# Down-projection weights cast to HBM images one stage early, in a two-layer hybrid encoder on eight cores

## The chip, the cores and the metric

The kernel runs on the 8 cores of one Trainium2 chip. Each core has TensorE (PE, matrix products), VectorE (DVE), ScalarE (ACT), GpSimd (POOL), the queue engine SyncE (SP) and 16 DMA engines between HBM and the on-chip memory. The cores share nothing but HBM: each runs the same program on its own two prompt sequences and its own sample. The metric is the device time of the slowest core, in microseconds (us), for one launch.

## What is computed

One inference step of a two-layer encoder. Per layer, for the rows `x` of every sequence:

```
h = rmsnorm(x, g_mix);  z = h @ w_in                      # 2048 columns, split among four mixers
x = x + concat(attention, gated conv, gMLP, pooling) @ w_out
up = rmsnorm(x, g_ffn) @ w_up                              # 2 * 2816 columns
up = causal_dwconv3(up, ffn_past);  gate, val = split(up)
x = x + (silu(gate) * val) @ w_down                        # 2816 -> 1024
```

A final RMSNorm follows, and the rows that later steps need are returned as states. There are 16 prompts of 2048 rows and 8 samples of 32 rows. All inputs are float32; this kernel multiplies in bf16.

## The kernel before

**Tiling and stages.** A core has 8 units of 512 prompt rows (2 prompts, 4 units each) and one sample part of 32 rows. `CHAIN` lists the 16 pairs of unit and layer: units 0 and 1 in layer 0, then 0 and 1 in layer 1, then 2 and 3, and so on. The program is a pipeline of stages. In stage s the mixer half of pair s and the feed-forward half of pair s - 1 run interleaved; stage 0 has no feed-forward half, and stage 16 has no mixer half. The sample rides along with pairs 0 and 2 (`final_x`), so stages 0 and 2 have two mixer parts and stages 1 and 3 two feed-forward parts.

**Slots of a stage.** `program` calls `slot_up` for j = 0 to 21 (`NJ`, also `NUT`) and then `slot_down` for d = 0 to 15 (`NDT`). In `slot_up` the matmuls of one up-projection tile `wsF` (128 x 2048 bf16, 512 KB) run: 16 of 512 columns, and where there is a sample 16 of 32 columns, one slot later. In `slot_down` those of one down-projection tile (128 x 1408 bf16, 352 KB) run: 11 of 512 columns. Each engine walks through the same slots with its own class (`TensorE`, `ScalarE`, `VectorE`, `GpSimd`, `SyncE`), so the order of each queue is that of the calls in `slot_up` and `slot_down`. An engine stops at a semaphore wait, and all that is behind it in its queue waits too. That holds for DMA issues as well.

**Weights.** They lie in HBM as float32: `wm` for the mixer (12 tiles per layer), `wu` for the up-projection (22) and `wd` for the down-projection (16). Each is read as float32 once per layer, in the cast stages: the mixer's in stages 0 and 2, the feed-forward's in stages 1 and 3 (`cast(i)` is true for pairs 0 and 2). There GpSimd issues a DMA that casts to bf16 on the way into an on-chip buffer (`wsM` or `wsF`), and SyncE, once the tile has landed, stores the bf16 tile to an image in HBM (`im_m`, `im_u`, `im_d`). Every other stage loads the image instead, by a DMA from SyncE.

**The feed-forward ring.** `wF` has four buffers. Tile t of stage s takes the buffer of the tile four places before it. `f_load(s, t)` is called three slots ahead (`f_load(s, j + 3)`), in GpSimd's queue where the tile is cast (line 1489) and in SyncE's where it is loaded (line 1693). It first waits for what `f_free` lists: the matmuls on the old tile, and in a cast stage also the landing of the old tile's store (`f_st`). `f_store` (line 1702) is called in SyncE's queue after the matmuls' slot and waits for the tile's cast to land (`f_landed`). Across a stage boundary `f_load` goes on with the first tiles of the next stage: in slots d = 13, 14 and 15 tiles 0, 1 and 2 of stage s + 1. `m_load` does the same for the three mixer buffers `wM` (line 1674 in SyncE, 1474 in GpSimd), with stores on line 1681.

**Around stage starts.** At the start of a stage SyncE loads the rotary tables (line 1623) and, if the stage begins a new unit in layer 0, the input rows `x_p` into `io` (line 1614). TensorE turns these rows in slots j = 1 to 4 (`load_turn`, line 591). Stages 0, 1, 4, 5, 8, 9 and so on do this.

**Start of the program.** `setup` of GpSimd issues seven casts of `wm`, and `first_tiles` at j = 8 of stage 0 issues the small constants and the other five. Four of the twelve sit in the `wsF` buffers and five in `act` until stage 1 needs the room. The first three `wu` casts are issued in slots d = 2, 4 and 8 of stage 0.

Of the kernel before, what the change touches and what calls it, by code (L numbers as in the profile page):

```python
# [15 lines left out]
DEPTH = 2  # L16
# [4 lines left out]
HK = NJ // 2  # L21
# [3 lines left out]
NUT = NJ  # L25
NDT = 16
NFT = NUT + NDT
NST = 16
# [10 lines left out]
CHAIN = [(u, l) for g in range(4) for l in range(DEPTH) for u in (2 * g, 2 * g + 1)]  # L39
# [173 lines left out]
def final_x(i):  # L213
    return 1 if i in (0, 2) else 0


def cast(i):
    return i in (0, 2)


class Engine:


# [6 lines left out]
    setup = fin_turn = fin_sq = fin_rs = fin_y = load_turn = load = state_mix = state_ffn = state_out = state_save = norm_sq = norm_sum = norm_rs = norm_hn = tables = piece  # L230
    proj_q = proj_k = conv_h = conv_c = conv_b = proj_u = gelu_u = value = value_rs = value_ln = gate = pool_in = pool_mean = pool_out = piece
    scores = exps = softmax = turn = attend = back = history = out = up = up_tail = halo = down_first = down = piece
    first_tiles = m_load = f_load = f_store = m_store = io_load = end = piece

    def program(self):
        parts = self.c.parts
# [18 lines left out]
    def slot_up(self, s, j, mp, fp, op):  # L255
# [41 lines left out]
                self.norm_sq(p, "M", j - 4)  # L297
        if s == 0 and j == 8:
            self.first_tiles()
        if j == 9:  # L300
            self.norm_rs(main, "M")
        if 10 <= j < 14:
# [203 lines left out]
class Places(Engine):  # L506
# [16 lines left out]
    def norm_sq(self, p, kind, k):  # L523
        self.c.ring["sq"].add(kind, *p.id, k)
# [900 lines left out]
class GpSimd(Engine):  # L1425
# [54 lines left out]
    def f_load(self, s, t):  # L1480
        c = self.c
        s, t = (s + 1, t - NFT) if t >= NFT else (s, t)
        if s > NST or not cast(s - 1):
            return
        for w in c.f_free(s, t):
            self.e.wait_ge(*w)
        l = CHAIN[s - 1][1]
        src, n = (c.d["wu"][l * NUT + t], 2048) if t < NUT else (c.d["wd"][l * NDT + t - NUT], HK * 128)
        self.e.dma_start(out=c.f_tile(s, t)[:, 0:n], in_=src).then_inc(*c.f_sig(s, t).inc("f", s, t))

    def norm_sq(self, p, kind, k):
        e, s, n = self.e, self.s, p.n
# [99 lines left out]
class SyncE(Engine):  # L1592
# [90 lines left out]
    def f_load(self, s, t):  # L1683
        c = self.c
        s, t = (s + 1, t - NFT) if t >= NFT else (s, t)
        if s > NST or cast(s - 1):
            return
        for w in c.f_free(s, t):
            self.e.wait_ge(*w)
        self.e.wait_ge(*c.f_stored(s, t))  # L1690
        l = CHAIN[s - 1][1]
        src, n = (c.d["im_u"][l * NUT + t], 2048) if t < NUT else (c.d["im_d"][l * NDT + t - NUT], HK * 128)
        self.e.dma_start(out=c.f_tile(s, t)[:, 0:n], in_=src).then_inc(*c.f_sig(s, t).inc("f", s, t))

    def f_store(self, s, t):
        c = self.c
        if not cast(s - 1):
            return
        l = CHAIN[s - 1][1]
        dst, n = (c.d["im_u"][l * NUT + t], 2048) if t < NUT else (c.d["im_d"][l * NDT + t - NUT], HK * 128)  # L1700
        self.e.wait_ge(*c.f_landed(s, t))
        self.e.dma_start(out=dst, in_=c.f_tile(s, t)[:, 0:n]).then_inc(*c.f_st(s, t).inc("f", s, t))
# [26 lines left out]
class Context:  # L1729
# [95 lines left out]
    def f_tile(self, s, t):  # L1825
        return self.m["wF"][self.fat["f", s, t] % 4]

    def f_sig(self, s, t):
        return (self.s.fcast if cast(s - 1) else self.s.fload)[self.fat["f", s, t] % 4]

    def f_st(self, s, t):
        return self.s.fstore[self.fat["f", s, t] % 4]
# [3 lines left out]

    def f_stored(self, s, t):
        s0 = 1 if CHAIN[s - 1][1] == 0 else 3
        return self.f_st(s0, t).at("f", s0, t)

    def f_free(self, s, t):
        kind, i, k = self.fring[self.fat["f", s, t] - 4]
        if kind == "m":
            return [self.m_done(i, k), self.m_st(i, k).at("m", i, k)]
        y = (i - 1, final_x(i - 1))
        done = self.s.pe_ffn.at("up", *y, k, 1) if k < NUT else self.s.pe_ffn.at("dn", *y, k - NUT)
        return [done] + ([self.f_st(i, k).at("f", i, k)] if cast(i - 1) else [])

    def rope_before(self, name, p):

# [44 lines left out]
def emit(known):  # L1895
# [21 lines left out]
    with ExitStack() as es:  # L1917
# [69 lines left out]
        def signal(name, step=1):  # L1987
            s = Signal(es.enter_context(nc.semaphore(name)), step, None if known is None else known[len(table)])
            table.append(s)
            return s  # L1990

        def many(name, n):
            return [signal(f"{name}{i}", 16) for i in range(n)]

        s = Signals()
# [3 lines left out]
        s.pool_mix, s.pool_ffn, s.pool_norm, s.pool_fin = (signal(n) for n in ("poolmix", "poolffn", "poolnorm", "poolfin"))  # L1999
        s.mcast, s.mload, s.mstore = many("mcast", 3), many("mload", 3), many("mstore", 3)  # L2000
        s.fcast, s.fload, s.fstore = many("fcast", 4), many("fload", 4), many("fstore", 4)
        s.acast, s.astore = many("acast", 5), many("astore", 5)
        s.ld_io, s.ld_tab, s.st_y, s.st_stg = many("ldio", 4), many("ldtab", 2), many("sty", 2), many("ststg", 2)
        s.st_gv = signal("stgv", 16)
# [2 lines left out]
        c = Context(m, d, s)  # L2007
# [24 lines left out]
def build_program():  # L2032
    _, known = emit(None)
    return emit(known)[0]
# [45 lines left out]
```

## Time and profile before

| | |
|---|---|
| runs shown | 3049.47 and 3485.22 us, median 3267.34 us |
| profiled execution | 3046.64 us |
| span of the slowest core in it (core 4) | 3045.1 us (all cores: 3030.4 to 3045.1) |
| matmuls on PE | 2831.4 us busy, 93% of the span |
| DVE, ACT, POOL busy | 1914.1, 1580.8, 1455.0 us |
| mean DMA throughput | 156 GB/s |
| PE idle time put down to DMA of feed-forward tiles | a few us each, in stages 1 to 4 |
| stage starts on core 4 (first up matmul) | stage 1 at 148.2, stage 2 at 367.8, stage 3 at 587.1, stage 4 at 797.3, stage 5 at 983.5, stage 8 at 1504.7 us |

The profile is that of one execution, whose own time of 3046.64 us lies 2.8 us under the lower of the two runs shown; the other is far above it and so is the median. Busy time of PE is the time in which a matmul is in flight. "Idle before" is the time that an engine stood still before an instruction, with the instruction or DMA that ended it. All times in the rows are in us from the start of the span unless marked ns.

### The profile page before, as it was taken

To read this page: it belongs to the slowest core of one execution; us is meant where nothing else is said; L and a number is where in the kernel's file an instruction comes from. 1 tells how busy PE (TensorE), PEld (TensorE's weight loads), DVE (VectorE), ACT (ScalarE), POOL (GpSimd) and SP (SyncE) were. 2 spreads that over 40 slices of the span, in tenths; PEclk is the share of its full clock that TensorE was granted. 3 is DMA by queue.
4 is the path that set the end of the run, shared out by engine and by line. 5 is a ranking of instruction groups with operands and counts; after the bars stand their busy time and mean duration, and the time that the engine had idled before them with its cause. 6 is when DMAs were issued, how large, how long until landed. Compare 5 with 4: busy or idle time off the path is not lost.

```text
span 3045.1 us, 58140 instructions; the slowest of 8 cores (3030.4 to 3045.1 us)
## 1 busy us (share of the span) xinstructions
PE 2831.4 (93%) x15590; PEld 1338.5 (44%) x15590; DVE 1914.1 (63%) x4137; ACT 1580.8 (52%) x3371; POOL 1455.0 (48%) x1649
## 2 busy tenths in 40 slices
PE   5789888889999999999999999999999999999997
PEld 2344434334444444444444444444444444444443
DVE  3477466486484766757575675758476575757562
ACT  2465264365464746545464754546374654536462
POOL 1365364265363645545363544535264553626462
PEclk7799999999999999999999999999999999999998
DMA  9388754798745535354544645444454644444353
GB/s 187 104 198 195 167 169 116 173 193 194 210 147 151 180 122 166 127 157 140 161 163 126 199 134 158 138 148 143 145 183 129 197 137 149 135 148 140 114 173 112
DMA packets 157023, 474.04 MB, mean 156 GB/s; under 512 B 17880, under 2 KB 20390, under 8 KB 156582
## 3 DMA queue, kind: packets, MB, share of 16 engines
q1 hardware_dynamic: 141990, 422.74, 43.4%
q0 software_dynamic: 14720, 47.59, 10.3%
q8 instruction: 141, 2.31, 0.3%
q14 instruction: 172, 1.41, 0.2%
HBM read 452.71 MB, written 65.12 MB: 170 GB/s over the span
## 4 chain that ended last, share of the span: by engine, by line
PE 66%; DVE 9%; issue 8%; DMA 6%; ACT 5%; POOL 4%; DVEq 0%; SPq 0%; ACTq 0%; POOLq 0%
PE psb L813 25%; PE psb L845 16%; PE psb L652 9%; PE psb L794 7%; PE psb L689 2%; POOL sq L1438 2%; DVE cc L1396 1%; DMA y_p<-scr 1%; DMA im_d<-wsF 1%; POOL act L1438 1%; DVE ast L1327 1%; ACT Pn L860 1%; PE psb L638 1%; DVE cc L1392 1%; ACT cc L860 1%
## 5 line engine op out<-in xcount | busy, mean ns | idle before, releaser
L813 PE MATMUL psb<-hnF,wsF 128*128 128x512 bf16 x5376 | 1214.1, 382 | 29.0 <-DMA wsF<-im_u 10.4
L813 PEld LDWEIGHTS psb<-hnF,wsF 128*128 128x128 bf16 x5376 | 517.3, 98 | 659.6 <-issue 68.9
L860 ACT ACTIVATE cc<-psb,coltS 128x512 f32<-128x512 f32 x704 | 476.7, 688 | 567.6 <-PE psb L813 453.1
L845 PE MATMUL psb<-act,wsF 128*128 128x512 bf16 x2816 | 659.2, 382 | 11.0 <-DMA wsF<-wd 7.2
L1438 POOL TENSOR_TENSOR cc<-cc,ct 128x511 f32<-128x511 f32 x352 | 446.9, 1269 | 185.2 <-DVE fhalo L1402 117.7
L1438 POOL TENSOR_TENSOR act<-cc 128x512 bf16<-128x512 f32 x352 | 462.8, 1316 | 0.1
L845 PEld LDWEIGHTS psb<-act,wsF 128*128 128x128 bf16 x2816 | 264.9, 98 | 317.6 <-issue 27.5
L652 PE MATMUL psb<-hnM,wsM 128*128 128x512 bf16 x1608 | 379.9, 382 | 9.2 <-ACT stg L860 3.7
L1392 DVE SCALAR_TENSOR_TENSOR cc<-psb,coltS,cc 128x511 f32<-128x511 f32 x352 | 262.5, 746 | 190.4 <-ACT cc L860 190.1
L1396 DVE SCALAR_TENSOR_TENSOR cc<-psb,coltS,cc 128x510 f32<-128x510 f32 x352 | 261.3, 742 | 54.1 <-ACT ct L860 52.8
L1394 DVE SCALAR_TENSOR_TENSOR cc<-psb,coltS,cc 128x510 f32<-128x510 f32 x352 | 263.4, 748 | 37.7 <-DVE cc L1392 1.4
L1438 POOL TENSOR_TENSOR sq<-hnF 128x512 bf16<-128x512 f32 x64 | 80.8, 1266 | 400.1 <-ACT hnF L860 251.8
L652 PEld LDWEIGHTS psb<-hnM,wsM 128*128 128x128 bf16 x1608 | 155.6, 98 | 202.6 <-issue 25.6
L860 ACT ACTIVATE ct<-psb,coltS 128x511 f32<-128x511 f32 x352 | 239.8, 681 | 0.0
L1438 POOL TENSOR_TENSOR cc<-cc,hcon 128x4 f32<-128x4 f32 x264 | 54.0, 204 | 388.9 <-DVE fhalo L1402 388.4
L860 ACT ACTIVATE cc<-cc 128x512 f32<-128x512 f32 x352 | 221.6, 630 | 21.7 <-POOL cc L1438 21.2
L794 PE MATMUL psb<-mixT,wsM 128*128 128x512 bf16 x960 | 223.5, 381 | 9.7 <-DMA wsM<-wm 8.8
L1380 DVE TENSOR_TENSOR xT<-psb,xT 128x512 f32<-128x512 f32 x128 | 88.4, 692 | 210.2 <-PE psb L794 210.0
L1411 DVE TENSOR_TENSOR xT<-psb,xT 128x512 f32<-128x512 f32 x128 | 88.3, 690 | 183.6 <-PE psb L845 183.0
L860 ACT ACTIVATE hnF<-xT 128x512 f32<-128x512 f32 x128 | 78.4, 626 | 237.5 <-DVE xT L1380 219.6
L1438 POOL TENSOR_TENSOR scr<-pp 64x526 f32<-64x526 f32 (+3 forms) x54 | 52.4, 970 | 252.8 <-ACT ast L860 95.4
L794 PEld LDWEIGHTS psb<-mixT,wsM 128*128 128x128 bf16 x960 | 92.3, 98 | 125.2 <-issue 18.8
(231 smaller groups left out, 3214.5 us busy)
## 6 DMA issues: line engine op xcount, KB each, us to landing
wsF<-im_u SPq DMA_DIRECT2D x308, 512.0 KB, 4.1
wsM<-im_m SPq DMA_DIRECT2D x168, 512.0 KB, 4.2
wsF<-im_d SPq DMA_DIRECT2D x224, 352.0 KB, 3.0
wsF<-wu POOLq DMA_DIRECT2D x44, 512.0 KB, 8.5
im_u<-wsF SPq DMA_DIRECT2D x44, 512.0 KB, 8.5
y_p<-scr SPq DMA_DIRECT2D x64, 256.0 KB, 2.6
io<-x_p SPq DMA_DIRECT2D x56, 256.0 KB, 7.0
wsF<-wd POOLq DMA_DIRECT2D x32, 352.0 KB, 6.8
```

Of the source, the lines that this page charges most:

```text
L652: ins = e.matmul(b[:, 0:n], lhsT=wt[:, o:o + 128], rhs=p.hnM[:, k, 0:n], start=k == 0, stop=k == 7)
L689: ins = e.matmul(b[0:nt, 0:384], lhsT=h, rhs=w, start=k == 0, stop=k == 7)
L794: ins = e.matmul(b[:, 0:n], lhsT=wt[:, o:o + 128], rhs=p.mixT[:, k, 0:n], start=q == 0, stop=q == 7)
L813: ins = e.matmul(b[:, p.sm * h * 256:p.sm * h * 256 + n], lhsT=wt[:, o:o + 128], rhs=p.hnF[:, k, 0:n], start=k == 0, stop=k == 7)
L845: ins = e.matmul(b[:, 0:n], lhsT=wt[:, k * 128:(k + 1) * 128], rhs=p.act[:, half * HK + k, 0:n], start=half == 0 and k == 0, stop=half == ...
L860: return self.e.activation(out=out, in_=in_, func=func, **kw)
L1380: e.tensor_tensor(out=p.xT[:, c, 0:n], in0=self.ps("wo", *p.id, c)[:, 0:n], in1=p.xT[:, c, 0:n], op=ALU.add).then_inc(*s.dve_x.inc("wo", * ...
L1392: e.scalar_tensor_tensor(out=c[:, 0, 1:n], in0=b0[:, 0:n - 1], scalar=tap[:, 0, j, 1:2], in1=c[:, 0, 1:n], op0=ALU.mult, op1=ALU.add).then ...
L1394: e.scalar_tensor_tensor(out=c[:, 0, 2:n], in0=b0[:, 0:n - 2], scalar=tap[:, 0, j, 0:1], in1=c[:, 0, 2:n], op0=ALU.mult, op1=ALU.add).then ...
L1396: e.scalar_tensor_tensor(out=c[:, 1, 2:n], in0=b1[:, 0:n - 2], scalar=tap[:, 1, j, 0:1], in1=c[:, 1, 2:n], op0=ALU.mult, op1=ALU.add).then ...
L1411: e.tensor_tensor(out=p.xT[:, c, 0:n], in0=self.ps("dn", *p.id, c)[:, 0:n], in1=p.xT[:, c, 0:n], op=ALU.add).then_inc(*s.dve_x.inc("dn", * ...
L1438: return self.e.tensor_tensor(out=out, in0=a, in1=b, op=op)
```

## The change

The 16 down-projection tiles of each layer are no longer cast into `wsF`. GpSimd casts them from HBM to HBM, from `wd` into the image `im_d`, and SyncE loads the image into `wsF` in the cast stages as it does in all others. Layer 0's casts are issued in stage 0 at j = 8, behind the mixer casts of `first_tiles`; layer 1's in stage 2, one in each slot j = 0 to 15. Four tiles share one new semaphore (`ahead`), and a load waits until its four have landed (`f_stored`). The stores `im_d<-wsF` are gone. The up-projection tiles are handled as before.

```diff
+def ahead(t):
+    return t >= NUT
+
+
...
             self.first_tiles()
+            for t in range(NUT, NFT):
+                self.f_ahead(1, t)
+        if s == 2 and j < NDT:
+            self.f_ahead(3, NUT + j)
         if j == 9:
             self.norm_rs(main, "M")
...
     def f_load(self, s, t):
         c = self.c
         s, t = (s + 1, t - NFT) if t >= NFT else (s, t)
-        if s > NST or not cast(s - 1):
+        if s > NST or not c.f_cast(s, t):
             return
         for w in c.f_free(s, t):
             self.e.wait_ge(*w)
         l = CHAIN[s - 1][1]
         src, n = (c.d["wu"][l * NUT + t], 2048) if t < NUT else (c.d["wd"][l * NDT + t - NUT], HK * 128)
         self.e.dma_start(out=c.f_tile(s, t)[:, 0:n], in_=src).then_inc(*c.f_sig(s, t).inc("f", s, t))
+
+    def f_ahead(self, s, t):
+        c, l = self.c, CHAIN[s - 1][1]
+        k = l * NDT + t - NUT
+        self.e.dma_start(out=c.d["im_d"][k], in_=c.d["wd"][k], max_dma_last_dim=HK * 128 * 4).then_inc(*self.s.ahead[l][(t - NUT) // 4].inc("f", s, t))
 
     def norm_sq(self, p, kind, k):
         e, s, n = self.e, self.s, p.n
...
-        if s > NST or cast(s - 1):
+        if s > NST or c.f_cast(s, t):
             return
         for w in c.f_free(s, t):
             self.e.wait_ge(*w)
...
-        if not cast(s - 1):
+        if not c.f_cast(s, t):
...
     def f_tile(self, s, t):
         return self.m["wF"][self.fat["f", s, t] % 4]
 
+    def f_cast(self, s, t):
+
+        return cast(s - 1) and not ahead(t)
+
     def f_sig(self, s, t):
-        return (self.s.fcast if cast(s - 1) else self.s.fload)[self.fat["f", s, t] % 4]
+        return (self.s.fcast if self.f_cast(s, t) else self.s.fload)[self.fat["f", s, t] % 4]
 
     def f_st(self, s, t):
         return self.s.fstore[self.fat["f", s, t] % 4]
...
+        if ahead(t):
+            k = (t - NUT) // 4
+            return self.s.ahead[CHAIN[s - 1][1]][k].at("f", s0, NUT + 4 * k + 3)
         return self.f_st(s0, t).at("f", s0, t)
 
...
         done = self.s.pe_ffn.at("up", *y, k, 1) if k < NUT else self.s.pe_ffn.at("dn", *y, k - NUT)
-        return [done] + ([self.f_st(i, k).at("f", i, k)] if cast(i - 1) else [])
+        return [done] + ([self.f_st(i, k).at("f", i, k)] if self.f_cast(i, k) else [])
 
     def rope_before(self, name, p):
...
+        s.ahead = [many(f"ahead{l}", 4) for l in range(DEPTH)]
```

The order of instructions on PE, ACT and DVE is the same as before. On GpSimd's queue, at j = 8 of stage 0, these rows stood (constants, five mixer casts, then the window sums of the pooling mixer):

```order
L1466 DMA wmTS<-wmT 128x1024
L1466 DMA bsrS<-bsr 2x640
L1466 DMA wpbS<-wpb 128x512
L1474 DMA act<-wm 128x2048 x5
L1438 TENSOR_TENSOR scr<-pp 64x526 x2
```

and now:

```order
L1474 DMA wmTS<-wmT 128x1024
L1474 DMA bsrS<-bsr 2x640
L1474 DMA wpbS<-wpb 128x512
L1482 DMA act<-wm 128x2048 x5
L1502 DMA im_d<-wd 128x1408 x16
L1446 TENSOR_TENSOR scr<-pp 64x526 x2
```

All 16 HBM-to-HBM casts have come in behind the last mixer cast and ahead of the pooling sums.

In stage 2 GpSimd's queue now has one such cast in each slot of the up-projection, here at its third and fourth (`cc` and `act` are the feed-forward's own work):

```order
L1446 TENSOR_TENSOR cc<-cc,hcon 128x2x2
L1446 TENSOR_TENSOR cc<-cc,ct 128x511
L1446 TENSOR_TENSOR act<-cc 128x512
L1502 DMA im_d<-wd 128x1408
L1446 TENSOR_TENSOR cc<-cc,hcon 128x2x2
L1446 TENSOR_TENSOR cc<-cc,ct 128x511
L1446 TENSOR_TENSOR act<-cc 128x512
L1502 DMA im_d<-wd 128x1408
```

Before, the same rows stood there without the DMA.

On SyncE's queue in stage 1, from slot j = 18 to the first slots of the down-projection, these rows stood:

```order
L1674 DMA wsM<-im_m 128x2048
L1702 DMA im_u<-wsF 128x2048 x3
L1674 DMA wsM<-im_m 128x2048
L1702 DMA im_d<-wsF 128x1408 x2
L1674 DMA wsM<-im_m 128x2048 x2
L1702 DMA im_d<-wsF 128x1408 x2
L1674 DMA wsM<-im_m 128x2048
```

and now:

```order
L1687 DMA wsM<-im_m 128x2048
L1706 DMA wsF<-im_d 128x1408
L1715 DMA im_u<-wsF 128x2048
L1706 DMA wsF<-im_d 128x1408
L1715 DMA im_u<-wsF 128x2048
L1706 DMA wsF<-im_d 128x1408
L1715 DMA im_u<-wsF 128x2048
L1687 DMA wsM<-im_m 128x2048
L1706 DMA wsF<-im_d 128x1408 x2
L1687 DMA wsM<-im_m 128x2048 x2
L1706 DMA wsF<-im_d 128x1408 x2
L1687 DMA wsM<-im_m 128x2048
```

The loads of the first three down tiles have moved from GpSimd's queue in between the last three stores of up tiles, and the stores of down tiles have given way to loads. The same holds in stage 3.

## Rows read from the trace of the kernel before

**Rows 1.** Windows of the trace, core 4, stages 1, 4 and 8.

```profile
core 4: us, PE busy (x) PEld busy (x) DVE busy (x) ACT busy (x) POOL busy (x), PEclk, DMA share, GB/s
148.20:367.80 219.60, 192.06 (x1411) 94.80 (x1412) 151.05 (x379) 110.96 (x277) 110.66 (x149) 0.96 0.85 190
...
797.30:983.50 186.20, 176.77 (x927) 85.79 (x924) 116.77 (x236) 100.97 (x208) 89.30 (x100) 0.98 0.52 162
...
1504.70:1686.20 181.50, 174.90 (x908) 82.93 (x907) 116.94 (x237) 99.19 (x205) 88.43 (x98) 1.00 0.50 157
```

**Rows 2.** Waits of PE, core 4: us in total, times, longest.

```profile
PE psb L813 <- DMA wsF<-im_u: 10.4, 4, 3.9
...
PE psb L845 <- DMA wsF<-wd: 7.2, 3, 3.9
```

**Rows 3.** Timeline of PE, core 4: start, length, work [idle before].

```profile
321.80 2.29 PE L845 MATMUL psb<-act,wsF 128*128 128x512 bf16 x5 [2.61 <-DMA wsF<-wd]
...
374.48 3.62 PE L813 MATMUL psb<-hnF,wsF 128*128 128x512 bf16 x16 [3.05 <-DMA wsF<-im_u]
...
752.24 2.29 PE L845 MATMUL psb<-act,wsF 128*128 128x512 bf16 x5 [3.93 <-DMA wsF<-wd]
...
812.08 1.94 PE L591 MATMUL psb<-identS,io 128*128 128x128 f32 x8 [6.04 <-DMA io<-x_p]
```

**Rows 4.** Windows as in rows 1, behind the last of these waits.

```profile
812.00:816.00 4.00, 3.92 (x18) 3.61 (x19) 0.00 (x0) 0.80 (x3) 0.00 (x0) 0.50 1.03 385
```

**Rows 5.** Timeline of the SP queue, core 4, starts of stages 4 and 8.

```profile
805.23 2.13 SPq L1614 DMA_DIRECT2D io<-x_p  x4
...
1504.02 2.08 SPq L1614 DMA_DIRECT2D io<-x_p  x4
```

**Rows 6.** Mixer casts of line 1474 in stage 0: first three, last five.

```profile
L1474 POOL DMA_DIRECT2D wsM<-wm x3: 557/558/786, 12.0 to 13.3; - x3
...
DMA to landing us min/median/max: 8.1/11.6/15.1
...
L1474 POOL DMA_DIRECT2D act<-wm x5: 548/567/587, 38.6 to 40.7; - x5
...
DMA to landing us min/median/max: 11.8/20.8/31.1
```

**Rows 7.** Four stores im_d<-wsF of line 1702, from 752 to 762.

```profile
DMA to landing us min/median/max: 2.6/4.8/8.6
```

**Rows 8.** Windows as in rows 1, in stage 0 and early stage 2.

```profile
75.00:107.00 32.00, 23.19 (x151) 11.58 (x152) 16.44 (x46) 18.54 (x66) 11.10 (x11) 0.78 0.09 35
368.00:448.00 80.00, 68.66 (x331) 30.16 (x329) 50.43 (x118) 51.29 (x89) 45.80 (x53) 1.00 0.54 170
```

**Rows 9.** Timeline of POOL, core 4, in stages 0 and 1.

```profile
93.36 2.25 POOL L1438 TENSOR_TENSOR scr<-pp 64x526 f32<-64x526 f32 x2 [52.09 <-DVE ast L1335]
...
183.08 0.59 POOL L1489 DMA_DIRECT2D wsF<-wu  x1 [9.33 <-DMA im_u<-wsF]
```

**Rows 10.** Page, DMA issues: count, KB each, median us to landing.

```profile
im_u<-wsF SPq DMA_DIRECT2D x44, 512.0 KB, 8.5
```

**Rows 11.** Timelines of the SP queue and of PE, around the last up tiles.

```profile
267.60 5.74 SPq L1702 DMA_DIRECT2D im_u<-wsF  x3
278.35 0.32 SPq L1674 DMA_DIRECT2D wsM<-im_m  x1
...
296.33 1.89 PE L652 MATMUL psb<-hnM,wsM 128*128 128x512 bf16 x8
```

**Rows 12.** Waits of PE on core 6, as in rows 2.

```profile
core 6 of [0, 1, 2, 3, 4, 5, 6, 7], span 3043.8 us
...
PE psb L591 <- DMA io<-x_p: 7.6, 2, 4.1
...
PE psb L813 <- DMA wsF<-im_u: 7.2, 3, 3.6
...
PE psb L845 <- DMA wsF<-wd: 6.7, 3, 3.9
```

More of the change, by code:

```diff
@@ L232 @@
     scores = exps = softmax = turn = attend = back = history = out = up = up_tail = halo = down_first = down = piece
-    first_tiles = m_load = f_load = f_store = m_store = io_load = end = piece
+    first_tiles = f_ahead = m_load = f_load = f_store = m_store = io_load = end = piece
     def program(self):
```

## The prediction

> **What bounds the kernel now.** I read the windows by stage first. In stage 8, where nothing is cast, PE is busy for 174.9 of 181.5 us at a clock of 1.00 [rows 1]: matmuls bound it, and nothing in the change touches them. Stage 1 takes 219.6 us with PE busy for 192.1, and stage 4, which has the same kinds of work as stage 8, takes 186.2, 4.7 us more [rows 1]. So the change can only win the idle time of PE that DMAs end in stages 0 to 4. The view of PE's waits prices it: 10.4 us until an up tile's image has landed, 7.2 us until a cast down tile has [rows 2]. The timeline says where. The down tiles are late in the middle of the down slots of stages 1 and 3 (2.61 and 3.93 us), the images in the first slots of stage 2 (the first of three waits is 3.05 us), and 6.04 us go at 812 us for the input rows of stage 4 [rows 3]. The reader is to see in the last one that it has the same cause as the others. SyncE issues these rows 7.9 us after the start of stage 4 (805.23 against 797.30), but 0.7 us before that of stage 8 [rows 1, 5]. In its queue there stand, ahead of them, the loads of up tiles 0 to 2, and at the end of a cast stage these wait until the stores of the last down tiles have freed the buffers.
>
> **What goes.** The stores `im_d<-wsF` and the casts into `wsF` are gone from stages 1 and 3. A down tile's buffer is free when its matmuls are done, as in all stages without casts. So I take off on core 4: 7.2 us (down tiles), 10.4 us (up images, nearly all in stage 2) and 6.0 us (input rows of stage 4, since 8.6 us of delay vanish against a wait of 6.04), 23.6 us together. PE then also keeps its clock: in the 4 us that hold the first work behind the 6.04 us wait it was granted 0.50, the lower level of 1.2 GHz [rows 4], so 2 us of work were lost there. For the other waits together I take 1 us. Sum on core 4: 26.6 us.
>
> **What comes: 16 casts in stage 0.** Issuing them takes GpSimd 16 x 0.57 us = 9.1 us [rows 6], in a gap of 52.09 us that ends at 93.36 [rows 9]: nothing. The transfers are the question, because no row has a cast from HBM to HBM. The last mixer cast lands at 40.7 + 31.1 = 71.8 us. Three casts of 512 KB in a row land (13.3 + 15.1 - 12.0 - 8.1) / 2 = 4.15 us apart, so 352 KB need 2.85 us [rows 6]. That is the lower bound c of one tile. The upper one adds a whole store of the same size, 2.6 us at its fastest [rows 7]: c = 5.45. At 2.85 the sixteen are through at 117.4 us, in a stretch in which DMA engines are busy for 0.09 of the time [rows 8]. The first `wu` cast queues behind them, lands 4.15 us later, at 121.6, and is wanted at 148.2 [rows 1]: hidden by 26.6 us. At 5.45 it lands at 163.2, 15.0 us late. I take 3.0, near the lower end, since one transfer reads and writes at once, and no cost. The Trainium skill (DMA: Bandwidth & Descriptors, Specifications) gives a core about 358 GB/s of HBM; reading 721 KB and writing 360 KB at that rate is an estimate of 3.0 us a tile, and the cost would still be nothing.
>
> **16 casts in stage 2.** They come one per up slot. In 368 to 448 us the DMA engines are busy for 0.54 of 80 us, 43 us [rows 8]; 16 x 2.85 = 46 us more make 89, slightly more than there is. The up images must share. A load is issued three slots ahead, and 16 matmuls take 3.62 us [rows 3], so it has 10.9 us. Under stage 1's load (share 0.85) 512 KB landed in 8.5 us at the median [rows 1, 10]. It fits, barely. If landings grew to 13 us, three loads in flight would bring a tile each 4.3 us instead of 3.6, 0.7 x 16 = 11 us. So 0 to 11; I take 2 us. GpSimd gets 16 x 0.59 = 9.4 us more to do [rows 9] in a stage in which it is busy for less than half the time.
>
> **SyncE's new order.** A load of a down tile waits for the store of the up tile four before it, and now the next store stands behind that load. Before, the stores of tiles 19 to 21 went out within 5.7 us from 267.6 [rows 11]. Now tile 19's stands behind a load that waits for tile 18's last matmuls, about 273 (the end of that row), and each next one after the previous landed: at 8.5 us each [rows 10] 281.5 and 290. The mixer load that was issued at 278.35 goes out at about 290.5 and lands at 299, wanted at 296.33 [rows 11]: 2.7 us late. At the 5 us or so that lighter traffic may give it is in time. 0 to 3 us in each of stages 1 and 3; I take 1 us each, 2 us.
>
> **Sum.** Core 4: 3045.1 - 26.6 + 2 + 2 = 3022.5 us. The slowest core need not be the same. Core 6 spans 3043.8 us and has less to win: 6.7 + 7.2, and 4.1 at the start of stage 4, 18.0 us [rows 12], with 2 us for the clock. It ends at 3043.8 - 20.0 + 4 = 3027.8 us. The profiled execution took 3046.64 us with a span of 3045.1, so 1.5 us are added: 3029.3 us, say 3029, 0.6% under its own time. Of the two runs shown the lower, 3049.47, is in line with that execution; the median of 3267.34 lies halfway to one of 3485 us, and I don't forecast against it.
>
> **Rivals.**
> 1. The won time is given back. The saturated stretch of stage 2 costs its 11 us and SyncE's order its 6 us, so 17 in place of 4, or other waits (VectorE, busy for 151 us of stage 1 [rows 1], is close behind PE there) take over what DMA gave up. For it: the 89 of 80 us. Against: cast stage 1 runs at 0.85 with short waits for tiles. Time: 3029 + 13 = 3042 us; 3036 to 3049.
> 2. Slower: the casts of stage 0 drain so slowly that the first `wu` tile is late, with all else as forecast. They decide from a c at which the delay eats the net 16 us that core 6 wins: 71.8 + 16c + 4.15 = 148.2 + 16, c = 5.5, the upper bound. At c = 6.5 the tile comes at 180.0, 31.8 us late: 3061 us. A measurement of this kernel tells a change from none at about 2%, 61 us; that takes 148.2 + 16 + 61, c = 9.3.
> 3. GpSimd is held up at issue. In stage 2 each of the sixteen issues stands ahead of the feed-forward sums of its slot, with VectorE busy beside it. If an issue took 3 us there, 16 x 2.4 = 38 us would come on GpSimd; were a third of that passed on to PE, 13 us, the time would be 3042 us, in full 3067. Against it: 0.59 us for an issue in stage 1, where VectorE is busy for 151 of 219.6 us [rows 1, 9]. The Trainium skill (SBUF — State Buffer, "A bandwidth-pool intuition that's wrong") has an issue from GpSimd at 620 ns alone and about 3100 ns beside a VectorE copy that holds the shared port; the 0.59 us of stage 1 do not show it.
> 4. The change does not free the starts of stages 2 and 4, because something else in SyncE's queue is late: only the 7.2 us go, 3042 us. Against it: stage 8 [rows 5].
>
> **How the numbers follow.** Forecast, 3015 to 3036: 0.64. Rival 1: 0.15. Rival 2: 0.08, of it 0.02 beyond 2%. Rival 3: 0.05, of it 0.01 beyond 2%. Rival 4: 0.05. More than forecast, because the clock or the slowest core gains more: 0.03, under 3015. The range of 3013 to 3052 leaves out rival 2 and the far half of rival 3, and about 0.05 for an execution that differs by its own scatter (the run at 3049.5 is 2.8 us above the profiled one). Faster by over 2% would be under 2986 us, more than all DMA waits of PE in these stages give: 0.01. Slower by over 2%: 0.03. Within 2%: 0.96.
>
> **What the profile of the changed kernel would show.** Right: no PE wait on `wsF<-wd`; those on `wsF<-im_u` down from 10.4 to under 2 us; the input rows of stage 4 issued within 1 us of its start, and no 6 us wait; stage 2 near 210 us and stage 4 near 181; the `wu` casts of stage 0 landed before 148. Wrong: a long wait for `wsF<-wu` at the start of stage 1 (rival 2), for `wsF<-im_u` in the slots j = 3 to 16 of stage 2, or for `wsM` at the first down slots of stages 1 and 3 (rival 1); issues of `im_d<-wd` over 1 us (rival 3). What would break the forecast most easily is c above 5, which nothing in the trace excludes by a measured row.

## The result and the profile after

The changed kernel is at 0.9972 of the time of the kernel before, with a 95% interval of 0.9964 to 0.9981: 0.28% faster, some 8.5 us. Its median is 3043.94 us, that of the kernel before, measured beside it, 3050.61 us. The profiled execution took 3042.92 us. (In some executions the cores of one die run at a lower clock and end later; ratios here leave these out, so they need not agree with the quotient of two medians, and where a profile is of that kind only cores 4 to 7 are read.) The time lies in the forecast range and on the forecast side, but the gain is a little under half of the forecast 17.6 us. These lines of the page of the changed kernel answer to the table ahead:

```profile
span 3041.4 us, 58108 instructions; the slowest of 8 cores (3022.4 to 3041.4 us)
...
PE 2833.8 (93%) x15590; PEld 1337.6 (44%) x15590; DVE 1917.9 (63%) x4137; ACT 1581.0 (52%) x3371; POOL 1453.9 (48%) x1649
...
DMA  9997595695545545454554645444554645344353
```

The slowest core is another one now. Span by core, before, in the view of the cores:

```profile
core 3: 3033.9 us, clock 0.977
core 4: 3045.1 us, clock 0.978
...
core 6: 3043.8 us, clock 0.978
```

and after:

```profile
core 3: 3041.4 us, clock 0.976
core 4: 3025.1 us, clock 0.976
...
core 6: 3035.5 us, clock 0.976
```

Core 4 gained 20 us and core 3 lost 7.5. All run the same program, so one core is no yardstick for a change of this size. From here on I use the mean of all eight: 3038.5 us before, 3029.7 after, 8.8 us less, which agrees with the measured ratio. The stage lengths, from the first up matmul of a stage to that of the next, averaged in the same way, and the mean idle time of PE that DMAs ended:

| mean of 8 cores, us | stage 0 | stage 1 | stage 2 | stage 3 | stage 4 |
|---|---|---|---|---|---|
| before | 148.1 | 214.5 | 220.4 | 208.8 | 185.2 |
| after | 147.8 | 214.2 | 223.6 | 206.0 | 178.1 |
| DMA waits before | | wd 3.7, wu 3.0, x_p 1.0 | wm 9.3, im_u 5.7 | wu 5.1, wd 3.9 | x_p 5.4 |
| DMA waits after | | x_p 4.5, wu 3.1 | wm 9.8, im_u 8.2 | wu 6.4 | none |

Windows of core 4 after, as in [rows 1] and [rows 8]: late stage 0 in two pieces, stages 1 to 4, and 368 to 448 us.

```profile
75.00:107.00 32.00, 23.69 (x154) 11.87 (x154) 16.57 (x46) 18.61 (x67) 11.40 (x12) 0.78 1.02 151
107.00:148.00 41.00, 31.41 (x217) 14.82 (x215) 17.69 (x60) 16.17 (x46) 14.75 (x27) 0.75 1.02 177
148.10:359.00 210.90, 190.32 (x1412) 94.16 (x1413) 145.86 (x378) 111.07 (x277) 101.69 (x133) 0.98 0.74 180
359.00:580.30 221.30, 189.10 (x1059) 86.69 (x1056) 125.77 (x303) 102.62 (x231) 105.53 (x136) 0.93 0.75 165
580.30:786.70 206.40, 186.57 (x1379) 91.03 (x1378) 142.09 (x374) 106.89 (x269) 100.25 (x131) 0.98 0.74 177
786.70:964.70 178.00, 174.95 (x931) 84.25 (x928) 116.75 (x237) 100.65 (x208) 89.33 (x100) 1.00 0.51 161
368.00:448.00 80.00, 69.28 (x318) 30.02 (x316) 53.21 (x124) 49.11 (x88) 55.55 (x70) 0.91 1.01 191
```

The share of DMA (the number before the last) tells the story. It fell in stages 1 and 3, from 0.85 to 0.74 in stage 1, and rose from 0.53 to 0.75 over stage 2. There the 80 us from 368 on are full, and PE's clock in the stage is 0.93 (0.96 before). Stage 4 is down to the work of stage 8, at a clock of 1.00. Its input rows are issued 0.95 us ahead of its start at 786.70, in the timeline of the SP queue:

```profile
785.75 2.08 SPq L1627 DMA_DIRECT2D io<-x_p  x4
```

The waits of PE on core 4, as in [rows 2]; none on a down tile is left:

```profile
PE psb L821 <- DMA wsF<-wu: 11.1, 8, 2.6
PE psb L802 <- DMA wsM<-wm: 10.2, 2, 7.1
...
PE psb L821 <- DMA wsF<-im_u: 7.1, 1, 7.1
...
PE psb L599 <- DMA io<-x_p: 3.1, 3, 2.0
```

The one wait of 7.1 us for an up image, read in full: the load was issued at 369.70, PE had ended its earlier work at 380.3, 10.6 us later, and the tile landed after 17.5 us. These rows are the load, its landing and the matmuls on the tile:

```profile
369.70 0.32 SPq L1706 DMA_DIRECT2D wsF<-im_u  x1
...
DMA to landing us min/median/max: 17.5/17.5/17.5
...
387.43 6.46 PE L821 MATMUL psb<-hnF,wsF 128*128 128x512 bf16 x16 [7.12 <-DMA wsF<-im_u]
```

The sixteen matmuls took 6.46 us, where [rows 3] has 3.62 us for sixteen, so the wait cost more than its own length. This wait stands 28 us behind the start of the stage, within the slots that the prediction named as a sign of rival 1. Of the other signs that it named, stage 2 is at 223.6 us and not near 210, stage 4 at 178.1 and not near 181. The first `wu` cast landed in time; the third landed at 143.0 us on core 4, but after 148 on cores 1, 2, 3, 5 and 6 (up to 151.4).

So two losses stand against the expected gains. The up images of stage 2 are later than before though their start has been freed, and in stage 1 the input rows take over what the down tiles gave up.

### The profile page after: what moved, and what is told of

It reads as the page before. It is cut to its first block, busy times and chain, and to the rows that moved or that the text cites. A ratio compares the mean times of both kernels' runs of the same rounds, so it can differ in the third digit from the quotient of the medians.

```text
span 3041.4 us, 58108 instructions; the slowest of 8 cores (3022.4 to 3041.4 us)
## 1 busy us (share of the span) xinstructions
PE 2833.8 (93%) x15590; PEld 1337.6 (44%) x15590; DVE 1917.9 (63%) x4137; ACT 1581.0 (52%) x3371; POOL 1453.9 (48%) x1649
## 4 chain that ended last, share of the span: by engine, by line
PE 69%; DVE 8%; issue 7%; DMA 6%; ACT 5%; POOL 3%; DVEq 0%; SPq 0%; ACTq 0%; POOLq 0%
PE psb L821 27%; PE psb L853 16%; PE psb L660 10%; PE psb L802 7%; PE psb L697 2%; POOL sq L1446 1%; DVE cc L1404 1%; POOL act L1446 1%; DMA wsF<-wu 1%; DMA io<-x_p 1%; DVE ast L1335 1%; ACT Pn L868 1%; ACT cc L868 1%; PE psb L646 1%; PE psb L830 1%
## 5 line engine op out<-in xcount | busy, mean ns | idle before, releaser
L1400 DVE SCALAR_TENSOR_TENSOR cc<-psb,coltS,cc 128x511 f32<-128x511 f32 x352 | 262.3, 745 | 203.0 <-ACT cc L868 202.8
L802 PE MATMUL psb<-mixT,wsM 128*128 128x512 bf16 x960 | 224.9, 383 | 10.6 <-DMA wsM<-wm 9.7
L1419 DVE TENSOR_TENSOR xT<-psb,xT 128x512 f32<-128x512 f32 x128 | 88.3, 690 | 186.2 <-PE psb L853 185.6
```

What stands on the lines that cost most here:

```text
L802: ins = e.matmul(b[:, 0:n], lhsT=wt[:, o:o + 128], rhs=p.mixT[:, k, 0:n], start=q == 0, stop=q == 7)
L1400: e.scalar_tensor_tensor(out=c[:, 0, 1:n], in0=b0[:, 0:n - 1], scalar=tap[:, 0, j, 1:2], in1=c[:, 0, 1:n], op0=ALU.mult, op1=ALU.add).then ...
L1419: e.tensor_tensor(out=p.xT[:, c, 0:n], in0=self.ps("dn", *p.id, c)[:, 0:n], in1=p.xT[:, c, 0:n], op=ALU.add).then_inc(*s.dve_x.inc("dn", * ...
```

## The experiments

All edits are shown against the changed kernel. The casts are placed by a table in most of them: `AT` maps a stage, a kind of slot (`u` up, `d` down) and its number to pairs of feed-forward stage and tile. `AHEAD` lists the feed-forward stages whose down tiles are cast ahead. The long line of the table is folded and cut here.

**Only layer 0 ahead.**

```diff
+AHEAD = (1,)
+AT = {(0, 'u', 8): [(1, 22), (1, 23),
...
+ (1, 37)]}
+
+
+def ahead(s, t):
+    return (1 if CHAIN[s - 1][1] == 0 else 3) in AHEAD and t >= NUT
...
-            for t in range(NUT, NFT):
-                self.f_ahead(1, t)
-        if s == 2 and j < NDT:
-            self.f_ahead(3, NUT + j)
+        for q, t in AT.get((s, "u", j), ()):
+            self.f_ahead(q, t)
```

> Only layer 0's down tiles are cast ahead (in stage 0); layer 1's are cast into the buffers in stage 3, as before. Theory A: the longer stage 2 of the change comes from the 16 casts issued in it, which share the DMA engines with the up images. Without them stage 2 falls under its length before (220.4 us, mean over the cores) to about 212, stages 3 and 4 stay near 209 and 185, stage 1 near 214; ratio to before about 0.997. Theory B: stage 2 is long because SyncE, no longer held by stores, issues its whole burst of loads and stores at once at the start of the stage. Then stage 2 stays at 220 to 224 and the ratio is 1.000 or a little over.

Measured: 0.9953, interval 0.9938 to 0.9969, which just overlaps that of the change. The stages say that half of the change does better than all of it. Read on cores 4 to 7 in all kernels, stages 1 to 4 take 812.5 us together against 821.2 in the change. Stage 2 takes 208.9 us, against 220.7 before and 223.4 in the change. Stages 3 and 4 take 207.5 and 185.6, against 205.6 and 178.0 in the change. The early window of stage 2 on core 4:

```profile
368.00:448.00 80.00, 74.92 (x369) 33.75 (x376) 62.81 (x145) 53.13 (x96) 53.44 (x61) 0.98 0.49 147
```

What follows: freeing the start of stage 2 is worth 11.8 us, and the sixteen casts of stage 2 cost 223.4 - 208.9 = 14.5 us, not 2. Six profiles with the start freed and the sixteen in slots 0 to 15 have stage 2 at 221.8 to 223.6 us, so the difference is well clear of scatter. In stage 4, where this kernel has the old stores ahead, the wait for input rows is still there, 6.1 us.

**Only layer 1 ahead.** The same mechanism with the casts of stage 2 alone.

```diff
+AHEAD = (3,)
+AT = {(2, 'u', 0): [(3, 22)], (2, 'u', 1): [(3, 23)],
...
+ (2, 'u', 15): [(3, 37)]}
```

> Only layer 1's down tiles are cast ahead (in stage 2); layer 0's are cast into the buffers in stage 1. Theory A: stage 2 is longer than the change's 223.6 us, about 228, as the old stores at its start and the new casts meet; stage 3 is near 206 and stage 4 near 178, and the waits of PE for input rows in stage 1 fall back from 4.5 to about 1 us; ratio about 0.999. Theory B: stage 2 as before, 220, stages 3 and 4 shortened by 10 us together; ratio about 0.997.

Measured: 0.9990, interval 0.998 to 1.0001. Stage 2 is at 231.2 us with 14.8 us of waits for up images: the late start of before and the full queue add up. Stages 3 and 4 are at 202.8 and 178.0. On core 4:

```profile
368.00:448.00 80.00, 58.92 (x256) 24.84 (x260) 42.06 (x97) 48.88 (x85) 49.80 (x65) 0.91 0.93 196
```

What follows: by itself the layer 1 half gives back in stage 2 (10.8 us) most of what it wins in stages 3 and 4 (13.2 us). The wait for input rows in stage 4, which stayed with layer 0 alone ahead, is gone here: it hangs on layer 1's stores. In stage 1, where nothing of it runs, the x_p wait is 0.6 us and stage 1 takes 213.7.

**Layer 1's casts six slots later**, behind the start of stage 2, still one in each slot.

```diff
+AHEAD = (1, 3)
...
+ (1, 37)], (2, 'u', 6): [(3, 22)], (2, 'u', 7): [(3, 23)],
...
+ (2, 'u', 21): [(3, 37)]}
```

> The change, with layer 1's casts issued in slots j = 6 to 21 of stage 2 in place of 0 to 15. Theory A: they miss the burst at the start of the stage and fall into longer slots; the waits for up images drop from 8.2 to 3 us or less, stage 2 to about 216, ratio to before about 0.995. Theory B: stage 2 stays at 222 to 224, ratio 0.997 as the change. A third way: the mixer casts issued from j = 14 on stand behind them in the same queue, and PE waits for wsM instead, in all 223 or more.

Measured: only two executions can be compared, 3035.17 and 3035.92 us, beside a fastest one of 3044.43 us of the kernel before; too few for an interval. Stage 2 took 222.4 us, 1.2 less than in the change. The waits for up images are gone (0.3 us), those for mixer casts rose from 9.8 to 16.0. Timeline of PE, core 2, the two longest of these waits there:

```profile
487.06 0.48 PE L701 MATMUL psb<-wsM,hnM 128*128 128x384 bf16 x1 [7.67 <-DMA wsM<-wm]
...
564.62 3.57 PE L806 MATMUL psb<-mixT,wsM 128*128 128x512 bf16 x8 [6.29 <-DMA wsM<-wm]
```

and its windows of the two stretches:

```profile
365.00:445.00 80.00, 74.55 (x369) 33.49 (x375) 60.09 (x141) 54.71 (x97) 57.63 (x71) 0.98 0.84 193
445.00:480.00 35.00, 27.58 (x153) 12.40 (x154) 20.71 (x46) 14.06 (x25) 21.30 (x25) 0.95 0.98 181
```

What follows: moving the sixteen off the start of the stage does not make them cheap. The DMA engines are as full in the second stretch (0.98) as those of the change were from 368 to 448 us (1.01), and PE now waits for the mixer casts, which stand behind the sixteen in GpSimd's queue. The up images are slower too, up to 15.3 us on core 4, but no matmul there waits for one. So in these later slots a load has more time than the 10.6 us of the late load of the change. This is the third way of the expectation, at 222.4 us where it had 223 or more.

**As many casts, thinned out**: five in the down slots of stage 1, nine in every second up slot of stage 2 from j = 5, two in its down slots.

```diff
+ (1, 37)], (1, 'd', 0): [(3, 22)], (1, 'd', 2): [(3, 23)], (1, 'd', 4): [(3, 24)], (1, 'd', 6): [(3, 25)],
+ (1, 'd', 8): [(3, 26)], (2, 'u', 5): [(3, 27)], (2, 'u', 7): [(3, 28)], (2, 'u', 9): [(3, 29)],
...
+ (2, 'u', 21): [(3, 35)], (2, 'd', 1): [(3, 36)], (2, 'd', 3): [(3, 37)]}
```

> The change, with layer 1's sixteen casts thinned out: five in every second down slot of stage 1 (d = 0 to 8), nine in every second up slot of stage 2 (j = 5 to 21), two at d = 1 and 3 of stage 2. Theory A (each stretch only has room for so many transfers, so the rate decides): waits for up images in stage 2 under 2 us, those for mixer casts near the 9.8 us of the change, stage 1 at 214 to 216, stage 2 at 209 to 213, ratio to before 0.993 to 0.994. Theory C (the work of 16 casts, 55 us of all DMA engines, shows up wherever it is put): stage 2 at 216 or more or stage 1 lengthened to match, ratio 0.996 to 0.997.

Measured: 0.9928, interval 0.9915 to 0.994. Stage 2 takes 213.1 us, 10.5 less than in the change, waits for up images are 0.3 us, and those for mixer casts stay at 9.7. On core 4:

```profile
368.00:448.00 80.00, 74.93 (x375) 33.46 (x374) 62.26 (x144) 53.12 (x96) 56.30 (x67) 0.98 0.67 159
```

How long the loads of up images took to land in this part of stage 2 (up to 450 us) shows what the casts do to them. In the kernel before, the change, and this one, on core 4, in that order:

```profile
L1693 SPq DMA_DIRECT2D wsF<-im_u x20: 319/320/630, 369.6 to 447.8; - x20
...
DMA to landing us min/median/max: 3.4/4.6/9.4
```

```profile
L1706 SPq DMA_DIRECT2D wsF<-im_u x18: 319/320/468, 359.3 to 438.2; - x18
...
DMA to landing us min/median/max: 6.8/12.9/20.2
```

```profile
L1710 SPq DMA_DIRECT2D wsF<-im_u x18: 319/320/320, 357.6 to 432.3; - x18
...
DMA to landing us min/median/max: 3.5/4.7/8.4
```

The late load of the change had 10.6 us from its issue to the time when PE wanted it. The median of the change is past that. The others stay under it even at their longest, and what the kernel before waits for here is the late issue of its first loads. What follows: the sixteen casts and their bytes are the same, and let in at a lower rate they cost far less. Two things move together here: the rate, and the number within stage 2, which is eleven in place of sixteen. No run has all sixteen in stage 2 at the lower rate. The five in stage 1 leave no trace: the stage takes 209.9 us, the least of all kernels with sixteen casts in stage 0.

**Six more casts in stage 0**, into a scratch image that nobody reads, ahead of the sixteen. This only adds work.

```diff
+            self.more_tiles()
...
+    def more_tiles(self):
+        for k in range(6):
+            self.e.dma_start(out=self.c.d["im_x"][k], in_=self.c.d["wd"][k], max_dma_last_dim=HK * 128 * 4).then_inc(*self.s.more.inc(k))
```

> The change, with six more casts of 352 KB from HBM to HBM into a spare tensor, issued ahead of the sixteen in stage 0. They price one such cast and the slack of stage 0. In the change sixteen took 61.1 us (landings 73.9 to 135.0), 3.8 us each, and the first up tile of stage 1 landed at 140.7 against a want of 148. Six more put it at about 163: PE starts stage 1 some 13 to 15 us late, stages 0 and 1 together grow by 10 to 15 us, ratio to before 1.001. If the queue had more slack than that, for example because casts run faster when they are queued deep, the growth is under 5 us and the ratio 0.998.

Measured: 1.0035, interval 1.0021 to 1.0049. Stage 0 takes 166.2 us on average, 18.4 more. Both are above what was expected (10 to 15 us, 1.001), which had been worked out from one core. Timeline of PE, core 4, the first work on an up tile of stage 1:

```profile
161.76 0.59 PE L835 MATMUL psb<-hnF,wsF 128*128 128x512 bf16 x1 [14.46 <-DMA wsF<-wu]
```

The six extra casts and the sixteen, issue and landing, on core 4 of this kernel:

```profile
L1485 POOL DMA_DIRECT2D im_x<-wd x6: 583/592/600, 41.3 to 43.9; - x6
...
DMA to landing us min/median/max: 31.2/40.6/52.7
...
L1511 POOL DMA_DIRECT2D im_d<-wd x16: 605/640/667, 44.4 to 52.0; - x16
...
DMA to landing us min/median/max: 54.7/76.6/104.2
```

and of the change, the five mixer casts ahead of them, and the first `wu` casts behind them:

```profile
L1502 POOL DMA_DIRECT2D im_d<-wd x16: 582/612/645, 41.7 to 49.4; - x16
...
DMA to landing us min/median/max: 29.1/60.4/81.6
...
L1482 POOL DMA_DIRECT2D act<-wm x5: 535/557/577, 39.2 to 41.2; - x5
...
DMA to landing us min/median/max: 7.3/14.0/23.5
...
L1497 POOL DMA_DIRECT2D wsF<-wu x3: 591/596/614, 107.5 to 128.4; - x3
...
DMA to landing us min/median/max: 14.6/27.2/28.1
```

In the change the last mixer cast lands at 41.2 + 23.5 = 64.7 us and the last down tile at 49.4 + 81.6 = 131.0 us, so c = 66.3 / 16 = 4.1 us. The first `wu` tile follows at 134.7 and is wanted at 148. With six more the last one lands at 52.0 + 104.2 = 156.2, 25.2 us later, 4.2 us for each. What follows: rival 2 is a true mechanism, and it was near. Core 4 had 13 us to spare, so there a fourth more cast would have begun to bring it on. On core 6 of the change the first tile landed at 107.2 + 34.7 = 141.9 us and the stage started at 146.1, so one more cast used up the spare time.

**Twelve casts in stage 0, four late in stage 1.** This tries whether it is the backlog of stage 0 that the input rows of stage 1 wait for.

```diff
+ (1, 33)], (1, 'u', 19): [(1, 34)], (1, 'u', 21): [(1, 35)], (1, 'd', 1): [(1, 36)], (1, 'd', 3): [(1, 37)],
```

> The change, with twelve of layer 0's casts in stage 0 and the last four in stage 1 (slots j = 19, 21, d = 1, 3). Theory A: the late input rows of stage 1 (4.5 us of PE's waits in the change, 1.0 before) stand in the backlog of the sixteen casts, which lasts until 135 us. With four fewer it ends near 120, the waits fall to 1 to 2 us, stage 1 by 2 to 3 us, ratio 0.9965. Rival: the rows are late because stores and loads of stage 1 itself crowd there; then the waits stay at 4 to 5 us and the ratio at 0.997.

Measured: 0.9953, interval 0.9938 to 0.9968. The x_p wait of stage 1 is 0.6 us and the stage takes 208.8. On core 4, landings of the input rows in 130 to 170 us, before, in the change and here:

```profile
L1614 SPq DMA_DIRECT2D io<-x_p x8: 327/426/592, 141.6 to 163.8; - x8
...
DMA to landing us min/median/max: 5.2/10.3/11.8
```

```profile
L1627 SPq DMA_DIRECT2D io<-x_p x8: 327/404/763, 140.5 to 167.7; - x8
...
DMA to landing us min/median/max: 4.3/14.2/19.4
```

```profile
L1631 SPq DMA_DIRECT2D io<-x_p x8: 327/443/599, 135.3 to 158.5; - x8
...
DMA to landing us min/median/max: 4.3/9.2/11.9
```

Here the casts of stage 0 are through at 119.3 us and the first `wu` tile lands at 121.7; in the change these are 131.0 and 134.7. On core 4 itself PE's wait for the rows did not grow from before to the change (4.3 and 3.1 us in all). The mean did, since in the change all eight cores wait, and before only three did.

The size needs care, since stage 1 scatters between executions. Seven profiles have the sixteen casts of the change in stage 0 and differ from it up to the down slots of stage 1 at most in the order of three stores (the last experiments but one). Sorted by the x_p wait of stage 1 (mean of 8 cores; the second of cores 4 to 7):

| x_p wait, us | 1.1 | 1.9 | 2.8 | 3.1 | 3.8 | 4.5 | 6.4 |
|---|---|---|---|---|---|---|---|
| stage 1, us | 209.9 | 210.6 | 211.3 | 211.4 | 213.5 | 214.2 | 216.2 |

Without this wait the stage is 208.3 to 209.8 us long in each, so it is the wait that makes the difference. Three profiles with twelve (this one and two below) lie at 208.8, 208.3 and 209.0 with waits of 0.6, 1.1 and 1.1. What follows: sixteen casts in stage 0 in place of twelve cost 212.4 - 208.7 = 3.7 us on average, between 1 and 8 in one execution. Why it differs so much between executions stays open. The interval of this run and that of the change just overlap, so the step is shown by the stages and not by the ratio.

**Both cures.** Twelve in stage 0, layer 1's sixteen thinned out from d = 5 of stage 1 on.

```diff
+ (1, 37)], (1, 'd', 5): [(3, 22)], (1, 'd', 7): [(3, 23)], (1, 'd', 9): [(3, 24)],
+ (2, 'u', 5): [(3, 25)], (2, 'u', 6): [(3, 26)], (2, 'u', 7): [(3, 27)], (2, 'u', 9): [(3, 28)],
...
```

> Both moves: twelve and four casts for layer 0, and layer 1's in down slots 5, 7, 9 of stage 1, eleven up slots between j = 5 and 21 and d = 1 and 3 of stage 2. Theory A: stages 1 to 4 together near 805 us against 828.8 before and 821.9 in the change, ratio 0.992. Theory C: 815 or more, ratio 0.996.

Measured: too few executions can be compared for an interval; the best took 3022.52 us, that of the kernel before beside it 3043.81. On cores 4 to 7 stages 1 and 2 took 208.3 and 214.8 us, with no wait for up images, and stages 1 to 4 together 806.6 us, near theory A.

**Stores before loads in SyncE's queue.** In the last three up slots of stages 1 and 3 the store of an up tile goes out ahead of the load of a down tile, which is close to the old order. First on the chip of the three kernels before, then again beside the change itself on one chip:

```diff
+            if s in (1, 3) and j >= 19:
+                self.f_store(s, j)
             self.f_load(s, j + 3)
             self.up(fp[0], j)
-            self.f_store(s, j)
+            if not (s in (1, 3) and j >= 19):
+                self.f_store(s, j)
```

> The change, with SyncE's stores of up tiles 19 to 21 issued ahead of the loads of down tiles 22 to 24 (stages 1 and 3), as the stores stood before. If the new order costs what the forecast took for it (1 us in each of the two stages, at most 3), stages 1 and 3 lose 2 us together and the ratio goes from 0.997 to 0.9965 or less. If it costs nothing, since no wait of PE for a mixer image or a down tile is left in the change's trace of those stages, stages 1 and 3 stay at 214 and 206 within their scatter of 3 us.

> The change itself, beside the next kernel on one chip. Its ratio to before was 0.9972 (0.9964 to 0.9981). If that holds here too, 0.9965 to 0.998, any ratio under it of the next kernel is that kernel's own. If it comes out at 0.996, the two are alike and the difference was one of chips and runs.

> SyncE's stores of up tiles 19 to 21 ahead of the loads of down tiles 22 to 24, once more, on the chip of the unaltered change. If the order costs the 2 us that the forecast took, this one is 2 us or 0.0007 under the change here. If it costs nothing, both ratios agree within 0.0005.

Measured: 0.9962 (0.995 to 0.9975) the first time. Side by side, the change 0.9974 (0.9963 to 0.9986) and this version 0.9966 (0.9952 to 0.998). Stage 1 took 211.4, 213.5 and 216.2 us, stage 3 205.7, 206.0 and 205.1. What follows: no difference that these runs resolve. Side by side the ratios differ by 0.0008, which is nearer to the 0.0007 expected for a cost of 2 us than to none, but each interval reaches 0.0012 or more to either side. No PE wait on a down tile or on a mixer image shows in stages 1 and 3 of the change, which speaks against a cost; one of a few us stays possible. The repetition confirms the result itself.

**All three together**, as the version to keep.

```diff
+ (1, 37)], (1, 'd', 5): [(3, 22)], (1, 'd', 7): [(3, 23)], (1, 'd', 9): [(3, 24)],
+ (2, 'u', 5): [(3, 25)], (2, 'u', 7): [(3, 26)], (2, 'u', 8): [(3, 27)], (2, 'u', 9): [(3, 28)],
...
+            if s in (1, 3) and j >= 19:
+                self.f_store(s, j)
```

> Twelve and four casts for layer 0, layer 1's sixteen thinned out over stages 1 and 2, and the stores first. If the gains of thinning out (stage 2 from 223.6 to 213) and of four fewer casts in stage 0 (waits for input rows of stage 1 from 4.5 to about 1 us) add up: ratio 0.992, stages 1 to 4 together near 805 us. If the four casts that moved into stage 1 meet layer 1's there and cost what they save: 0.993, 807 us, the same as thinning out alone.

Measured: 0.9920, interval 0.9905 to 0.9936, against 0.9974 for the change on the same chip. The profiled execution took 3024.16 us, cores from 3004.2 to 3022.6, stages 1 to 4 together 806.4 us (change 821.9, before 828.8). The intervals of this one and of the thinned casts alone overlap, so what the other two edits add is not shown.

## Why the prediction was right or wrong

**Right: the down tiles.** The 7.2 us of core 4 were 7.6 us on average (3.7 + 3.9), and no wait for a down tile is left. **Right: stage 4.** The input rows are issued ahead of the stage's start, the 6 us wait and the low clock behind it are gone, and the stage is 7.1 us shorter on average, where 8 us were forecast for core 4. That the stores of the last down tiles held up SyncE's queue was the true reading of [rows 5], and rival 4 is out. **Right in direction, low in size: the start of stage 2.** It gave 11.8 us in the run that has it alone, where 5.7 us of waits for up images had stood there on average.

**Wrong: "It fits, barely ... So 0 to 11; I take 2 us."** This is the step that failed. The sixteen casts of stage 2 cost 14.5 us, not 2, and outside the bounds I had set. There were three faults in it. The price of a cast was taken at 2.85 us, scaled from casts into on-chip buffers; measured it is 4.1 us in stage 0, and with that the demand of 368 to 448 us is 43 + 16 x 4.1 = 109 us of 80, not 89. The lead of 10.9 us, itself about right (10.6 at the late load), was compared with landings of 8.5 us at a share of 0.85, but at 1.01 the median was 12.9 and the longest 20.2. And the bound of 11 us counted only the waits for up images. Those account for 8.8 us of the 14.5 on the same cores 4 to 7; 2.6 us are other waits, and the rest fell on the matmuls themselves, at a clock of 0.91 in these 80 us where the kernel with layer 0 alone had 0.98. The prediction had worked out a demand beyond what there is and yet taken the value next to zero. The overrun of 29 us is not the cost either, which was half of it: the stage goes on behind the 80 us with engines that are not full.

**Wrong: "I take 3.0, near the lower end ... and no cost" in stage 0.** c was 4.1 on core 4, between the bounds. The check that I made, the first `wu` tile, held: 134.7 against a wanted 148. But the casts until 131.0 us pushed the three `wu` casts back, to 143.0 us for the last, and these met what SyncE issues from 136 us on for the start of stage 1, which I had not looked at. On core 4 the input rows landed 14.2 us after issue at the median, where the kernel before had 10.3 and the twelve-cast kernel 9.2, and the mean wait for them rose from 1.0 to 4.5 us. In this execution it took nearly all of the 3.7 us that the down tiles had given in stage 1; the mean of the seven profiles in the table is 3.4 us. The Trainium skill (DMA: Bandwidth & Descriptors, Specifications) with 358 GB/s had led to an estimate of 3.0 us for such a cast, and the measured 4.1 us stands in its place.

**Open: SyncE's new order, "I take 1 us each".** The runs do not resolve it, and no wait in the trace shows it.

**Rivals.** Rival 1 is what happened, at 3043.94 us in its band of 3036 to 3049, and through the saturated stretch that it named; of its other half, SyncE's order, nothing is shown. Rival 2 did not occur, and six more casts show how near it was. Rival 3 is false: the sixteen issues of stage 2 took 561 ns at the median, in the view of their line:

```profile
L1502 POOL DMA_DIRECT2D im_d<-wd x16: 552/561/572, 367.6 to 443.9; - x16
```

The 3100 ns that the Trainium skill (SBUF — State Buffer, "A bandwidth-pool intuition that's wrong") has for a DMA from GpSimd beside a VectorE copy did not occur in any of the sixteen, with VectorE busy for 53.21 us of the 80 from 368 on.

**The basis.** Costing core 4 and then the slowest core was no fault of size: by the mean waits of all cores the same forecast would have been 7.6 + 6.0 + 5.4 + 3 - 4 = 18 us. Measured were 8.8. The missing 9.2 us are 12.5 in stage 2 and 3.5 in stage 1, less the 5.8 that the freed start of stage 2 gave beyond its waits, to within 1 us. But which core ends last could not be foreseen from one profile, as cores 3 and 4 changed places by 27 us. That core 4 itself ended at 3025.1 us, 2.6 us from the 3022.5 forecast for it, is therefore luck.

## What to carry to other kernels

Price a transfer that is moved by the free time of the DMA engines in the stretch that it goes into, and at the rate at which it will be issued: when the engines' busy time plus the new demand exceeds the stretch, expect waits on PE. Here 29 us too many cost 14.5, and hardly less with the casts six slots later (stage 2 at 222.4 us against 223.6). Look at every transfer whose issue falls into the backlog or shortly behind it, not at the next one in the same queue alone. If the stage as a whole has room, let the transfers in at every second slot rather than one in each, and start some of them a stage earlier: with eleven of the sixteen casts in stage 2 the stage was about 4 us longer than with none (213.2 against 208.9, cores 4 to 7), in place of 14.5.

## What the runs showed of the hardware that I had not expected

A cast from HBM to HBM of a tile of 352 KB takes 3.7 to 4.2 us (the sixteen in a row: 66.3 us in the change; (156.2 - 43.9 - 52.7) / 16 = 3.7 us behind the six extra ones). The estimate for the same output on-chip, scaled from the 4.15 us between larger casts, was 2.85 us. With two queues sharing full engines, the landing of a 512 KB load grew from 4.6 us to 12.9 at the median, so that lead times read in a lighter stretch say little.

A wait costs more than its length when the clock falls in it. In 368 to 448 us of the change PE had 0.91 in the mean. In smaller windows on core 4:

```profile
388.00:392.00 4.00, 4.00 (x11) 1.32 (x9) 0.12 (x1) 0.69 (x1) 0.00 (x0) 0.50 1.02 167
...
392.00:440.00 48.00, 45.06 (x222) 19.90 (x220) 36.41 (x84) 32.81 (x55) 34.79 (x44) 0.99 1.00 188
440.00:448.00 8.00, 7.34 (x27) 3.05 (x28) 6.23 (x15) 2.29 (x5) 3.65 (x4) 0.79 1.02 178
```

Behind the wait of 7.12 us that ended at 387.43, PE worked at 0.50, the lower level of 1.2 GHz. Then it had 0.99 for 48 us, with the DMA engines full all the time, so it is not the full engines that hold the clock down. It fell once more behind a wait of 2.64 us for VectorE that ended at 440.66. Three waits of 2.79 to 3.92 us in the same stretch of the kernel before left the clock at 1.00, so the length of a wait alone does not tell whether the clock falls.
